# Re-ordered weight splits, first expert's start and overflow list in a two-layer attention/Hyena/MoE kernel

## What was changed

Five parts. (1) Layer 0's modulation unit 10 moves in front of gate unit 15, and the split of output unit 16 moves from behind the last gate products to ahead of them. (2) On DVE the splits of units 8 and 9 move behind the product that Hyena's transforms wait for. (3) The first expert: high parts of its up and down weights move ahead on ACT, its up low part goes into the output projection and its down low part takes the place of the up one in the gather; its window is copied at block 2; its gate and up products no longer wait for the last gather block; a one-element Silu is put ahead of the token copies. The second expert's down weights are fetched ahead of the third's gate and up. (4) The overflow list is no longer built ahead of the experts but in the overflow branch; in its place stands a flag of two to four small DVE instructions. (5) Expert buffers move from the token-turn region into the space of `h`, so the branch does not turn the tokens again.

```diff
-        early, behind = [], {9: (4,), 10: (5,), 11: (6,), 12: (7,), 13: (8,), 14: (9,), 15: (10, 11)}
+        early, behind = [], {9: (4,), 10: (5,), 11: (6,), 12: (7,), 13: (8,), 14: (9, 10), 15: (11,)}
...
-        spare_scratch = kb(53, 57)
+        spent = h.rearrange("p k s t -> p (k s t)").bitcast(F32)
+        spare_scratch = spent[:, 3072:4096]
...
-                views.append(work[:, at:at + words])
+                views.append(spent[:, at:at + words])
...
                 fetch_expert(1, 1, up, x)
-                with sp.Fori(2, NE) as e:
+                fetch_expert(1, 2, down, x)
+                x = expert_at(2)
+                fetch_expert(2, 0, gate, x)
+                fetch_expert(2, 1, up, x)
+                with sp.Fori(3, NE) as e:
                     x = expert_at(e)
                     fetch_expert(e, 0, gate, x)
                     fetch_expert(e, 1, up, x)
...
-                sp.wait_ge(*after("spare_listed", l))
-                overflow = sp.value_load(spare_list[0:1, 0:1], min_val=0, max_val=SPARE + NE - 1)
+                sp.wait_ge(*after("windows_ready", "flag", l))
+                overflow = sp.value_load(flag[0:1, 0:1], min_val=0, max_val=1)
                 with sp.If(overflow > 0):
+                    sp.wait_ge(spare_dve(l), LISTED[l])
...
+                pe.wait_ge(*after("input_lo", l, nb - 2, 1))
+                pe.wait_ge(X["gate_lo"], reached(l, 0, 2, 1))
+                pe.wait_ge(X["window_copied"], reached(l, 0))
+                gate_up(0, 0, cap(l, 0)).then_inc(X["gate_mm"], 1)
+                pe.wait_ge(X["up_lo"], reached(l, 0, 2, 1))
+                pe.wait_ge(*after("choice_copied", l, nb - 2))
+                pe.wait_ge(*after("weights_kept", l))
+                gate_up(1, 2, cap(l, 0)).then_inc(X["up_mm"], 1)
                 pe.wait_ge(*after("input_lo", l, nb - 1, 1))
-                pe.wait_ge(*after("input_lo", l, nb - 2, 1))
-                pe.wait_ge(*after("weights_kept", l))
-                expert_in(0)
                 expert_in(1)
-                pe.wait_ge(*after("spare_listed", l))
-                overflow = pe.value_load(spare_list[0:1, 0:1], min_val=0, max_val=SPARE + NE - 1)
+                pe.wait_ge(*after("windows_ready", "flag", l))
+                overflow = pe.value_load(flag[0:1, 0:1], min_val=0, max_val=1)
                 expert_out(1, -1)
...
-                        for p in range(where(l, group) + 1, where(l, group + 1) + 1 - (half and b == 2)):
+                        for p in range(where(l, group) + 1, where(l, group + 1) + 1):
...
-                    for p in range(*((where(l, 12) + 1, where(l, 13) + 1) if half == 0 else (where(l, 16), where(l, 17) + 1))):
+                    for p in range(*((where(l, 12) + 1, where(l, 13) + 1) if half == 0 else (where(l, 17), where(l, 17) + 1))):
...
+                unit_hi(0, 0)
+                unit_hi(0, 1)
+                squares(1)
+                scaled(1)
+                act.wait_ge(*after("logits_turned", l))
+                m4 = n // P
+                f(rt[:, 0:NE * m4], ps[2][:, 0:NE * m4], ACT.Sigmoid).then_inc(*now("aff", l))
+                unit_hi(0, 2)
+                f(small[:, 56:57], small[:, 60:61], ACT.Silu)
...
+                    if b == 2:
+                        act.wait_ge(*after("input_lo", l, 1, 1))
+                        act.wait_ge(*after("pads_cleared", l))
+                        window_copy(0)
...
                     if c == 1:
                         split(l, 7)
-                    if c == 3:
-                        split(l, 8)
-                    if c == 5:
-                        split(l, 9)
                 tt(z[:, 2:4, 0:n], z[:, 2:4, 0:n], z[:, 4:6, 0:n], ALU.mult).then_inc(*now("u_ready", l))
+                split(l, 8)
+                split(l, 9)
+
...
+                    if c in (4, 5):
+                        unit_lo(0, 1, 0, (c - 4,))
...
-                unit_lo(0, 1)
+                unit_lo(0, 2)
                 for b in range(nb):
                     if b + 1 < nb:
                         choose(b + 1)
+                    else:
+                        dve.wait_ge(*after("weights_mm", l, b))
+                        nc.vector.tensor_reduce(w_slot[:, 0:nb].unsqueeze(2), ps[3][:, 0:3 * nb].rearrange("p (b c) -> p b c", c=3), AX.X, ALU.add
+                                                ).then_inc(*now("weights_kept", l))
                     for half in range(2):
...
-                    if b == 1:
-                        unit_lo(0, 2)
...
                     nc.vector.tensor_copy(windows, slot_start).then_inc(*now("windows_ready", l))
-                    link(tt(at_product, at_place, along(load), ALU.mult))
-                    link(nc.vector.tensor_reduce(slot_total, at_product, AX.X, ALU.add))
-                    first_of, count_of = slot_start, slot_total
+                    link(ts(key, rank, HEAD + 0.5, float(CAP[0] - C), ALU.is_lt, ALU.mult))
+                    link(stt(key, load, -float(C), key, ALU.add, ALU.is_gt))
                 else:
...
-                hv = hits.rearrange("p (j i) -> p j i", j=MORE)
-                places = cur[:, 32:].unsqueeze(1).to_broadcast([P, MORE, SPARE])
-                js = table("count").unsqueeze(2).to_broadcast([P, MORE, SPARE])
-                for q, field in enumerate((table("row"), spread, place)):
-                    link(tt(hv, places, js, ALU.is_equal))
-                    link(tt(hv, hv, field.unsqueeze(1).to_broadcast([P, MORE, SPARE]), ALU.mult))
-                    link(nc.vector.tensor_reduce(listed[:, q * MORE:q * MORE + MORE], hv, AX.X, ALU.add))
-                nc.vector.tensor_copy(spare_list, listed).then_inc(*now("spare_listed", l))
+                    link(ts(key, load, float(C), None, ALU.is_gt))
+                link(nc.vector.tensor_reduce(slot_total[:, 0:1], key, AX.X, ALU.max))
+                nc.vector.tensor_copy(flag, slot_total[:, 0:1]).then_inc(*now("windows_ready", "flag", l))
 
                 def hidden_lo(e, off):
...
+                    listing = [0]
+
+                    def listed_by(ins_):
+
+                        listing[0] += 1
+                        ins_.then_inc(spare_dve(l), 1)
+                        dve.wait_ge(spare_dve(l), listing[0])
+
...
```

More of the change, by code:

```diff
@@ L225, in build @@
         order = misc[:, 412:428].bitcast(mybir.dt.int32)
+        flag = misc[:, 524:525].bitcast(mybir.dt.int32)
         slot_expert, rank, slot_start, slot_total, load, key = (misc[:, a:a + NE] for a in (428, 444, 460, 476, 492, 508))
@@ L330, in turn_bank @@
             return u % 2 if u < 4 else u % 4
-        def turns(l):
-            return (2, 1)[l]
         def quarters(l, t):
@@ L342, in build @@
         SPARE_DVE = 11
+        LISTED = (28, 26)
         def reached(l, e, per=1, i=0):
@@ L440, in _ @@
                         with sp.If(row > 0):
-                            sp.wait_ge(spare_dve(l), j * SPARE_DVE + 1)
+                            sp.wait_ge(spare_dve(l), j * SPARE_DVE + (LISTED[l] + 1))
                             for i, w in enumerate((gate, up, down)):
@@ L966, in _ @@
                 he, sg, hid, hl = expert_buffers(l)
[L968 to L973, removed]
                 def gather_mm(o, k, chosen):
@@ L1052, in _ @@
                 expert_out(NE - 1, 0)
-                R = turns(l)
-                SPARE_PE, SPARE_ACT = R + 4, R + 7
+                SPARE_PE, SPARE_ACT = 4, 7
                 with pe.If(overflow > 0):
+                    pe.wait_ge(spare_dve(l), LISTED[l])
                     with pe.Fori(0, MORE) as j:
@@ L1059, in _ @@
                         with pe.If(row > 0):
[L1061 to L1069, removed]
+                            pe.wait_ge(spare_dve(l), j * SPARE_DVE + (LISTED[l] + 4))
                             wide = sel.rearrange("p b t s -> p (b t s)")[:, 0:4 * C].rearrange("p (t s) -> p t s", t=4)
@@ L1073, in _ @@
                             last.then_inc(spare_pe(l), 1)
-                            pe.wait_ge(spare_dve(l), j * SPARE_DVE + 8)
+                            pe.wait_ge(spare_dve(l), j * SPARE_DVE + (LISTED[l] + 8))
                             gate_up(0, 4, C).then_inc(spare_pe(l), 1)
                             gate_up(1, 2, C).then_inc(spare_pe(l), 1)
-                            pe.wait_ge(spare_dve(l), j * SPARE_DVE + 10)
+                            pe.wait_ge(spare_dve(l), j * SPARE_DVE + (LISTED[l] + 10))
                             for c in range(KD):
@@ L1427, in unit_hi, with window_copy @@
                         f(whi[:, i, half_at(half)], stage[:, i, half_at(half)], ACT.Copy).then_inc(X[NAMES[i] + "_hi"], 1)
+                def window_copy(e):
+                    m_cols = cap(l, e)
+                    if isinstance(e, int) and e == 0:
+                        source = sorted_h[:, :, SHIFT:SHIFT + m_cols]
+                    else:
+                        w = act.value_load(windows[0:1, bass.ds(e, 1)], min_val=0, max_val=2 * n)
```

(105 more changed lines are left out.)

6 lines of the change are left out of this document (removed).

## What the kernel has to compute

```python
def merge_branches(a, b, m, p_gate, w_pa, w_pb, w_pc, w_out):
    ga, gb, gm = jnp.split(jax.nn.sigmoid(p_gate), N_BRANCH, axis=-1)
    y = ga * (a @ w_pa) + gb * (b @ w_pb) + gm * (m @ w_pc)
    return y @ w_out
...
def moe_ffn(h, router_w, router_b, w_gate, w_up, w_down):
    aff = jax.nn.sigmoid(jnp.einsum('bld,de->ble', h, router_w, preferred_element_type=jnp.float32))
    ...
    out = jnp.zeros_like(h)
    for e in range(N_EXPERTS):
        hid = jax.nn.silu(h @ w_gate[e]) * (h @ w_up[e])
        out = out + comb[..., e:e + 1] * (hid @ w_down[e])
    return out
```

## The kernel as it stood

| | |
|---|---|
| time, median of 3 runs | 1611.19 us (1607.98 to 1614.09) |
| the profiled execution | 1609.67 us, span 1607.8 us |
| PE busy | 1296.8 us (81%) |
| DVE busy | 1116.8 us (69%) |
| ACT busy | 965.2 us (60%) |
| mean granted TensorE clock | 0.899 |
| HBM read | 320.24 MB, 200 GB/s over the span |
| chain that ended last | PE 46%, DVE 24%, ACT 11%, DMA 10%, issue 6% |

### One profiled run, no edit

The page is one execution under the profiler, slowest core; times in us unless marked ns, Lnnn a source line. Parts: engine busy times, 40 slices in busy tenths (PEclk is TensorE's granted clock), DMA queues, the critical chain, the costliest instruction groups (busy, mean ns, idle before and its releaser), DMA issues.

```text
span 1607.8 us, 36961 instructions
## 1 busy us (share of the span) xinstructions
PE 1296.8 (81%) x15913; PEld 941.2 (59%) x15950; DVE 1116.8 (69%) x1358; ACT 965.2 (60%) x1082; POOL 29.2 (2%) x31
## 2 busy tenths in 40 slices
PE   4698789899998857999998777887899756776675
PEld 2454344544444337998898444446788536766664
DVE  6745655437557287799998476577387478999993
ACT  5727543343543364699997456765464466888882
POOL 3300000000000000000000000000000000000000
PEclk8798999999999978999999887889999867889887
DMA  9220214025444020699998344027176314999981
GB/s 370 99 79 10 105 53 157 1 105 210 170 164 190 1 102 5 250 403 422 422 422 328 158 151 184 10 106 288 53 263 262 157 53 166 421 421 423 421 352 69
DMA packets 41547, 322.68 MB, mean 201 GB/s; under 512 B 4715, under 2 KB 8108, under 8 KB 9196
## 3 DMA queue, kind: packets, MB, share of 16 engines
q1 hardware_dynamic: 40764, 319.46, 50.1%
q0 software_dynamic: 688, 1.85, 0.4%
HBM read 320.24 MB, written 1.05 MB: 200 GB/s over the span
## 4 chain that ended last, share of the span: by engine, by line
PE 46%; DVE 24%; ACT 11%; DMA 10%; issue 6%; SPq 2%; DVEq 1%; ACTq 0%
PE banks L503 43%; DVE wlo L1575 15%; DMA stage<-in_moe_w_gate 10%; ACT whi L1123 5%; DVE arena L1575 5%; ACT arena L1123 4%; PE banks L739 1%; SPq L387 1%; DVE arena L1579 1%; ACT L1123 1%; PE banks L1089 1%; DVE arena L1806 1%; ACT h L1123 1%; DVE arena L1583 1%; DVE xT L1583 1%
## 5 line engine op out<-in xcount | busy, mean ns | idle before, releaser
L1575 DVE TENSOR_TENSOR wlo<-stage,whi 128x2048 bf16<-128x2048 f32 (+4 forms) x288 | 673.9, 2374 | 113.1 <-ACT whi L1123 112.0
L503 PE MATMUL banks<-arena,whi 128*128 128x64 bf16 (+4 forms) x6650 | 522.6, 219 | 131.1 <-DVE wlo L1575 109.2
L1123 ACT ACTIVATE whi<-stage 128x2048 bf16<-128x2048 f32 (+4 forms) x288 | 562.4, 1972 | 39.0 <-DMA stage<-in_moe_w_gate 18.9
L503 PEld LDWEIGHTS banks<-arena,whi 128*128 128x128 bf16 x6656 | 434.5, 103 | 174.9 <-issue 88.8
L503 PE MATMUL banks<-arena,wlo 128*128 128x64 bf16 (+4 forms) x3325 | 480.7, 219 | 1.9 <-issue 1.9
L1123 ACT ACTIVATE arena<-banks 128x512 f32<-128x512 f32 (+7 forms) x351 | 174.2, 522 | 387.9 <-PE banks L503 288.7
L503 PEld LDWEIGHTS banks<-arena,wlo 128*128 128x128 bf16 x3328 | 330.5, 103 | 20.0 <-issue 3.6
L503 PE MATMUL banks<-h,whi 128*128 128x512 bf16 (+1 forms) x1232 | 297.1, 334 | 31.5 <-DVE h L1575 28.5
L503 PE MATMUL banks<-arena 128*128 128x128 bf16 (+8 forms) x1255 | 202.2, 322 | 55.3 <-DVE arena L1575 31.1
L503 PE MATMUL banks<-h,wlo 128*128 128x512 bf16 (+1 forms) x618 | 206.7, 334 | 0.1
L503 PEld LDWEIGHTS banks<-h,whi 128*128 128x128 bf16 x1248 | 121.1, 99 | 117.6 <-issue 19.1
(11 more groups left out here) (151 smaller groups left out, 915.9 us busy)
## 6 DMA issues: line engine op xcount, KB each, us to landing
stage<-in_moe_w_gate SPq DMA_DIRECT2D x64, 1024.0 KB, 9.7
stage<-in_moe_w_up SPq DMA_DIRECT2D x64, 1024.0 KB, 9.7
stage<-in_moe_w_down SPq DMA_DIRECT2D x64, 1024.0 KB, 9.3
stage<-in_w_mod SPq DMA_DIRECT2D x24, 2048.0 KB, 9.0
stage<-in_unit_gt SPq DMA_DIRECT2D x12, 2048.0 KB, 8.2
stage<-in_unit_p SPq DMA_DIRECT2D x4, 2048.0 KB, 8.4
stage<-in_unit_out SPq DMA_DIRECT2D x4, 2048.0 KB, 8.5
stage<-in_unit_hy SPq DMA_DIRECT2D x6, 1024.0 KB, 4.8
```

The source lines that it names most:

```text
L503: return nc.tensor.matmul(o, a, b, start=start, stop=stop)
L1123: return nc.scalar.activation(o, i, func, **kw)
L1575: return nc.vector.tensor_tensor(o, a, b, op)
```

## A guess before measuring

Chains of short waits were taken as the bound, with a throughput limit (DMA, DVE) only inside the experts. Gains 2 + 4.5 + 8 + 10 + 11 + 5.5 = 41 us, taken as 38, gave 1573 us, range 1560 to 1590.

## On the chip

The edit saved 2.7% of the run time.

The changed kernel takes 1565.97 us (median; 1565.18 to 1569.37) against 1609.59 us for the kernel before in the same comparison: a ratio of 0.9727, 95% interval 0.9697 to 0.9757. That is 44 us, with 39 to 49 us in the interval. The profiled execution has a span of 1563.4 us.

What follows compares the result with a forecast made beforehand.

Steps and rivals of the forecast that it cites:

- the 3 us set aside for losses: Whole kernel: some of the summed 41 us lost to splits colliding elsewhere and a lower clock after new waits; 38 taken.
- Hyena in layer 1: Two subtractions of 4.43 and 4.42 us stand ahead of the product PE needs; 8 us gained, layer 0 nothing.
- Output projection in layer 0: Gate unit 15 three places behind unit 14 meets the same 8 us wait one unit earlier; 2 us gained.
- Output projection in layer 1: Split goes behind gate work, removing 8 us of waits; last gated values still cost 3 to 4; 4.5 us gained.
- Gather: Down-weight subtraction at block 1 goes, worth 4.91 us idle in layer 0, about the same in layer 1; 10 us.
- first product, list and table load: First gate product's 3.93 us wait goes, 3 to 4 us per layer; list and table load about 2 each; 11 us.
- The table load ahead of the token copies: Second expert: about 2 us gained from the table load, counted within the 11 us term.
- Experts: One 1 MB-half pair fewer in the stream: up to 5 us in layer 1, 1 to 2 in layer 0; 5.5 us.

## Looking back

### Why the prediction was right, and where its terms were off

The forecast was 1573 us (1560 to 1590) by a sum of waits taken from the chain that ended last; the kernel took 1566 us. The main cause of the 44 us is the way from the first token gather to the steady stream of expert weights: the fetch of the third expert's gate weights comes 15 us sooner behind the gather in each layer. With three parts of this undone together (the first expert's splits, its early gate product, the overflow list) the kernel took 1595.3 us, 27.4 us more, and the stages from the gather to the last expert's gate product were 10.1 and 15.3 us longer in the trace. Hyena's order is the second cause: with it alone undone the kernel took 1577.4 us, 11.3 us more by time and 8.9 us in its stage. The fetch order adds some 3 us. By time these three make 27.4 + 11.3 + 4.2 = 43 of 44 us, each uncertain by 5 to 6 us; by the stages of the traces they make 25.4 + 8.9 + 2.9 = 37 us, and 3.5 us of layer 1's output projection and 3.9 us of a stretch without any edit come on top.

That the total came within 7 us is in part luck, as misses of both signs met in it. By the stages: up to layer 0's gather 2 us gained were predicted and 0.4 us were lost; from the gathers to the last experts' gate products 26.5 us were predicted (10 + 11 + 5.5) and 29.1 us gained; layer 1's Hyena gave 8.9 us for 8, its output projection 3.5 us for 4.5; the stretch without an edit gave 3.9 us for nothing, the end lost 0.6 us, and the 3 us set aside for losses were too many.

**Hyena in layer 1 (predicted 8 us, layer 0 nothing): right.** Two 4.4 us subtractions stood ahead of the product that PE needs. With them put back PE waited 7.1 us, and its granted clock was 0.91 instead of 1.00 over the stretch, for 8.9 us. In layer 0 the transforms start 1.8 us sooner than before, as the projections ahead of them do, and the stage takes 28.3 us with either order, so nothing was gained there.

**Output projection in layer 0 (predicted 2 us gained): wrong sign, small.** The prediction took the high copy and the subtraction, 8 us on the chain, as a wait of PE. It saw that gate unit 15 now stands three places behind unit 14 and meets the same wait one unit earlier, and still booked 2 us. PE was idle for 5.6 us before and for 5.3 us after, and the start of the second half of the first output unit went from 1.7 us ahead before this stage (447.83 against 449.57) to 0.9 us ahead after it (513.32 against 514.18): 0.9 us were lost. The 49 matmuls behind the wait ran at a lower clock in both: 12.28 us at 0.87 before and 13.48 us at 0.80 after, where 10.74 us at 1.00 is usual. The two sequence changes were not run alone.

**Output projection in layer 1 (predicted 4.5 us): borne out by the waits.** PE waited 8.3 us for the subtraction of the output unit; now that wait is gone, and two of 1.5 us for the last gated values stand there. From Hyena to the gather the stage is 3.5 us shorter. This was read from the traces only, and with the list or Hyena's order undone the stage took another 1.7 to 3.1 us less, so the 3.5 us are uncertain by as much.

**Gather (predicted 10 us) and first product, list and table load (predicted 11 us): the waits were right, the clock behind them was left out, and the list was priced too low.** At the third expert's fetch the gain of both layers is 30.3 us and not 21. PE's idle time from the gather to that fetch fell by 20.9 us (from 9.9 to 0 in layer 0, from 14.9 to 3.8 in layer 1), as much as was summed. The other 9.4 us are shorter matmuls: 5.1 us less busy time in layer 0 at a granted clock of 0.95 instead of 0.86 (790 and 800 matmuls), and 4.2 us less in layer 1 at 0.84 instead of 0.69 (344 matmuls in both). The prediction spoke of the clock only as a loss behind new waits. With the splits back the kernel took 1576.7 us (9.2 us more). With the first gate product behind the last block again it took 1573.0 us, and a 3.93 us wait came back in layer 0; from the gather to the last gate product it took 3.6 and 3.7 us more.

The list was priced, with the table load, at about 2 us a layer, with no working given. In the kernel before, the second expert's subtraction came 1.6 us behind the list in layer 0 and directly behind it in layer 1, so little of the list showed as a wait of its own. With the list back in the changed kernel the time was 1576.8 us, 10.8 us more, and 2.6 and 6.8 us in the two stages. The gate product now comes sooner, ACT's copy is done sooner, and the 11 us list, half hidden before, would be the last thing to end. The three parts overlap: undone one at a time they cost 14.6 (splits), 10.2 (gate product) and 14.1 us (list) at the third expert's fetch, 38.9 us, and undone together 29.7 us. A hidden cost has to be priced again at the place where it stands after the other parts of the change.

**The table load ahead of the token copies: not free.** The prediction booked it as a gain at the second expert and overlooked that it goes somewhere. ACT's timeline of the changed kernel, layer 0:

```profile
572.35 3.70 ACT L1117 ACTIVATE whi<-stage 128x2048 bf16<-128x2048 f32 x2
576.06 1.28 ACT L1117 ACT_TABLE_LOAD   x1
577.36 0.20 ACT L1117 ACTIVATE small<-small 128x1 f32<-128x1 f32 x1
577.47 7.92 ACT L1117 ACTIVATE arena<-banks 128x512 bf16<-128x512 f32 x16
```

The load and the one-element Silu stand in front of the copies that PE waits for (4.91 us, before 2.69 us), and from the first product behind the output units to the gather layer 0 takes 49.25 us where it took 48.04 us. With the first expert's splits, gate product and list undone and the Silu left in place the wait is still 4.91 us, so it is the load's and not the splits'. In the kernel before the load stood ahead of the first expert's Silu, also on the chain, so in layer 0 it was moved rather than removed. It was not undone alone. The Trainium skill, ScalarE: Activation LUTs, What ACT_TABLE_LOAD costs, puts the load at about 1283 ns, and this trace agrees with 1.28 us; of the drain of about 1380 ns that the section adds, these rows show nothing, as the next instruction starts 0.02 us behind the load.

**Experts (predicted 1 to 2 us in layer 0, up to 5 us in layer 1): too high, and one give-back missed.** The earlier fetch of the second expert's down weights was worth 3 us in layer 1 (213.8 us with the old order, 210.9 us with the new) and nothing in layer 0. Beyond that, layer 0's expert stage is 4.0 us longer than before: counted from the gather, the fetches start 15 us sooner and the last gate product comes only 11 us sooner. In the first 60 us (from 629 us on, before from 640 us on) PE is busy 56.5 us at 244 GB/s of transfers (before 56.8 us at 275 GB/s), and from the second expert's first product to 700 us it has no idle time of 0.5 us or more in either kernel, so PE's work on the wide first experts sets the pace there and the fetches cannot keep their whole lead. Of the 4.0 us, 2.6 us are lost between the third and the fourth expert's gate fetch (18.17 us, before 15.61 us) and 1.4 us behind, where the transfers run at 422 GB/s and a fetch of gate weights comes mostly every 14.9 us instead of every 14.7 us; why the latter changed is open. With the three parts undone and the new fetch order kept, the first of these distances was 15.16 us and the stage took 217.3 us, as before the change, so the give-back follows from the earlier start and not from the fetch order. In layer 1 every start that was tried with the new fetch order kept its stage at 210 to 211 us and the gain reached the end whole. The Trainium skill, HBM Reference, Specifications (TRN2), says that a core streaming alone measures about 425 GB/s; the expert stages agree with 422 GB/s.

**Clock in layer 1's attention: not in the sum.** 3.9 us between the end of layer 0's experts and layer 1's Hyena belong to no edit. Over the last 80 us ahead of Hyena's last projection the granted clock was 0.85 before and 0.89 after, a mix of the levels of 1.2 and 2.4 GHz. The kernels with a part undone fall on the two sides: with the list or Hyena's order undone the clock there was 0.85 and the stretch took 229.9 and 229.8 us, as before (230.4); with the splits, the gate product, the fetch order or all three parts undone it was 0.89 and 225.6 to 226.6 us, as in the changed kernel (226.5). As the kernel with all three parts undone has the list ahead of the experts too, the list is not the cause, and Hyena's order is not needed for it; what decides between the two stays open.

### What to carry to other kernels

Where a stage is a chain of short waits between engines, ask of each one what ends last behind it once the other edits are in: here the list alone cost 10.8 us, the splits 9.2 us, the early product 4.8 us and the three together 27.4 us, so a list that seemed almost hidden became one of the two largest of them. Price the matmuls behind a wait with the wait: of 30.3 us at the third expert's fetch 9.4 us were the same work at a higher granted clock. Follow a gain into the next throughput-limited stage before booking it: it arrived whole in layer 1, where transfers were the limit, and lost 4 of 15 us in layer 0, where PE was busy for 56.5 of the first 60 us. When a unit is moved in a ring of three slots, count again which unit now stands three places ahead of each one, since the wait may only change its place.

### What was not expected of the hardware

A removed wait gave back more than its own length. In Hyena the 7.1 us wait came with 1.8 us of slower matmuls, the granted clock over the stretch being 0.91 with it and 1.00 without it, for the same 223 matmuls; up to the first gather behind it 7.2 of the 8.9 us were left. In layer 1 from the gather to the third expert's fetch PE's idle time fell from 14.9 to 3.8 us and the same 344 matmuls took 17.2 us instead of 21.4 us, at 0.84 instead of 0.69.
